# Expert loop: gate and up of expert e+1 ahead of down of expert e, with the weight loads in the same order

### What does this kernel compute?

```python
def expert_ffn(h, expert_idx, gate_w, w_gate, w_up, w_down):
    T, D = h.shape
    A = T * TOP_K
    flat_e = expert_idx.reshape(-1)
    order = jnp.argsort(flat_e)
    sorted_e = flat_e[order]
...
    def run(args):
        xb, e = args
        hid = jax.nn.silu(xb @ w_gate[e]) * (xb @ w_up[e])
        return hid @ w_down[e]

    ys = lax.map(run, (xs, block_expert)).reshape(P, D)
    contrib = ys[dest].astype(jnp.float32) * gate_w.reshape(-1)[order][:, None]
    return jax.ops.segment_sum(contrib, token_sorted, num_segments=T).astype(h.dtype)
...
def reference(x, c, ctx, c_ctx, norm1_g, norm2_g, ada_w, ada_b, w_in, w_out, pool_w, pool_scale,
...
    for l in range(DEPTH):
...
        x = x + g1 * (mix @ w_out[l])
        h2 = modulate(x, norm2_g[l], sh2, sc2).reshape(B_ * L, D_MODEL)
...
        if ctx_out:
...
            y = hier_moe(jnp.concatenate([h2, h2c], axis=0), *moe_args)
            x = x + g2 * y[:B_ * L].reshape(B_, L, D_MODEL)
            ctx = ctx + cg2 * y[B_ * L:].reshape(B_, C, D_MODEL)
        else:
            y = hier_moe(h2, *moe_args)
            x = x + g2 * y.reshape(B_, L, D_MODEL)
    return x
```

### What was edited?

TensorE runs gate and up of e+1, then the hidden transpose of e, the gather's transpose of e+2, and down of e. ScalarE and VectorE are put in the matching order. SyncE queues gate and up of e ahead of down of e-1; the number of loads, their sizes, their slots and the arithmetic stay the same.

```diff
--- before.py
+++ after.py
@@ -432,12 +432,21 @@
                 sp.wait_ge(s_op.h, s_op.at(l, 2 * len(QTL[l])))
                 load_gu(l, 1, 1, s_wgu[1].h)
                 load_dn(l, 1, 1, s_wdn[1].h)
-                with sp.Fori(1, E // 2) as i:
+                sp.wait_ge(s_gu.h, s_gu.at(l, 1))
+                load_gu(l, 2, 0, s_wgu[0].h)
+                sp.wait_ge(s_gu.h, s_gu.at(l, 2))
+                load_gu(l, 3, 1, s_wgu[1].h)
+                sp.wait_ge(s_dn.h, s_dn.at(l, 1))
+                load_dn(l, 2, 0, s_wdn[0].h)
+                with sp.Fori(2, E // 2) as i:
                     for q in range(2):
+
                         sp.wait_ge(s_gu.h, s_gu.at(l, 2 * i + q - 1))
                         load_gu(l, 2 * i + q, q, s_wgu[q].h)
-                        sp.wait_ge(s_dn.h, s_dn.at(l, 2 * i + q - 1))
-                        load_dn(l, 2 * i + q, q, s_wdn[q].h)
+                        sp.wait_ge(s_dn.h, s_dn.at(l, 2 * i + q - 2))
+                        load_dn(l, 2 * i + q - 1, 1 - q, s_wdn[1 - q].h)
+                sp.wait_ge(s_dn.h, s_dn.at(l, E - 2))
+                load_dn(l, E - 1, 1, s_wdn[1].h)
 
                 sp.wait_ge(s_dn.h, s_dn.at(l, E - 1))
                 sp.wait_ge(s_ovi.h, s_ovi.at(l, 1))
@@ -768,32 +777,55 @@
                                      wt[:, w0 + 8192 + j * D + u * 512:w0 + 8192 + j * D + (u + 1) * 512], start=(j == 0), stop=(j == 3))
                     ins.then_inc(s, 1)
 
-                def expert(i, q, last):
+                def enter(i, q):
+
                     e = 2 * i + q
                     pe.wait_ge(s_gtc.h, s_gtc.at(l, e + 1))
                     pe.wait_ge(s_wgu[q].h, s_wgu[q].at(l, 32 * i + 32))
                     gate_up(q, q * SLOT, s_gu.h)
-                    if not last:
-
-                        pe.wait_ge(s_xg[1 - q].h, s_xg[1 - q].at(l, 16 * i + 16 * (q + 1) if q == 1 else 16 * i + 16))
-                        gather_T(1 - q, xg[:, 1 - q], s_gt.h)
+
+                def turn(i, q):
+
+                    e = 2 * i + q
                     pe.wait_ge(s_hid.h, s_hid.at(l, e + 1))
                     hid_T(s_ht.h)
+
+                def fetch(i, q):
+
+                    pe.wait_ge(s_xg[q].h, s_xg[q].at(l, 16 * i + 16))
+                    gather_T(q, xg[:, q], s_gt.h)
+
+                def leave(i, q):
+
+                    e = 2 * i + q
                     pe.wait_ge(s_htc.h, s_htc.at(l, e + 1))
                     pe.wait_ge(s_wdn[q].h, s_wdn[q].at(l, 16 * i + 16))
                     if type(i) is not int or i > 0:
                         pe.wait_ge(s_y.h, s_y.at(l, e - 1))
                     down(q, q * SLOT, s_dn.h)
 
-                pe.wait_ge(s_xg[0].h, s_xg[0].at(l, 16))
-                gather_T(0, xg[:, 0], s_gt.h)
-                expert(0, 0, False)
-                expert(0, 1, False)
-                with pe.Fori(1, E // 2 - 1) as i:
-                    expert(i, 0, False)
-                    expert(i, 1, False)
-                expert(E // 2 - 1, 0, False)
-                expert(E // 2 - 1, 1, True)
+                fetch(0, 0)
+                enter(0, 0)
+                fetch(0, 1)
+
+                def round_(i):
+
+                    enter(i - 1, 1)
+                    turn(i - 1, 0)
+                    fetch(i, 0)
+                    leave(i - 1, 0)
+                    enter(i, 0)
+                    turn(i - 1, 1)
+                    fetch(i, 1)
+                    leave(i - 1, 1)
+                round_(1)
+                with pe.Fori(2, E // 2) as i:
+                    round_(i)
+                enter(E // 2 - 1, 1)
+                turn(E // 2 - 1, 0)
+                leave(E // 2 - 1, 0)
+                turn(E // 2 - 1, 1)
+                leave(E // 2 - 1, 1)
 
                 pe.wait_ge(s_y.h, s_y.at(l, E))
                 pe.wait_ge(s_ovi.h, s_ovi.at(l, 1))
@@ -1026,31 +1058,47 @@
                 def silu(q, s):
                     A(sil[64:128, :], ps[0:64, q, :], ACT.Silu).then_inc(s, 1)
 
-                def expert(i, q, last):
+                def rows_in(i, q):
+
                     e = 2 * i + q
-                    if not last:
-                        act.wait_ge(s_gt.h, s_gt.at(l, e + 2))
-                        if type(i) is not int or i > 0 or q:
-                            act.wait_ge(s_gu.h, s_gu.at(l, e))
-                        evac_hs(1 - q, s_gtc.h)
+                    act.wait_ge(s_gt.h, s_gt.at(l, e + 1))
+                    evac_hs(q, s_gtc.h)
+
+                def gated(i, q, first=False):
+
+                    e = 2 * i + q
                     act.wait_ge(s_gu.h, s_gu.at(l, e + 1))
-                    if type(i) is not int or i > 0 or q:
+                    if not first:
                         act.wait_ge(s_hid.h, s_hid.at(l, e))
                     silu(q, s_sil.h)
+
+                def rows_out(i, q):
+
+                    e = 2 * i + q
                     act.wait_ge(s_dn.h, s_dn.at(l, e + 1))
                     if type(i) is not int or i > 0:
                         act.wait_ge(s_scat[q].h, s_scat[q].at(l, 16 * i))
                     evac_y(q, s_y.h)
 
-                act.wait_ge(s_gt.h, s_gt.at(l, 1))
-                evac_hs(0, s_gtc.h)
-                expert(0, 0, False)
-                expert(0, 1, False)
-                with act.Fori(1, E // 2 - 1) as i:
-                    expert(i, 0, False)
-                    expert(i, 1, False)
-                expert(E // 2 - 1, 0, False)
-                expert(E // 2 - 1, 1, True)
+                rows_in(0, 0)
+                gated(0, 0, True)
+                rows_in(0, 1)
+                gated(0, 1)
+                rows_in(1, 0)
+                rows_out(0, 0)
+                gated(1, 0)
+                rows_in(1, 1)
+                rows_out(0, 1)
+                with act.Fori(2, E // 2) as i:
+                    gated(i - 1, 1)
+                    rows_in(i, 0)
+                    rows_out(i - 1, 0)
+                    gated(i, 0)
+                    rows_in(i, 1)
+                    rows_out(i - 1, 1)
+                gated(E // 2 - 1, 1)
+                rows_out(E // 2 - 1, 0)
+                rows_out(E // 2 - 1, 1)
                 act.wait_ge(s_scat[0].h, s_scat[0].at(l, 16 * E // 2))
                 n_ov = act.value_load(ovi[0:1, 0:1], min_val=0, max_val=NOV[l])
                 with act.Fori(0, NOV[l]) as j:
@@ -1506,22 +1554,31 @@
                 def evac_hT(s):
                     V.tensor_copy(hidT[:], ps[:, 3, 0:256].rearrange("p (j n) -> p j n", j=4)).then_inc(s, 1)
 
-                def expert(i, q):
+                def products(i, q, first=False):
+
                     e = 2 * i + q
                     v.wait_ge(s_sil.h, s_sil.at(l, e + 1))
-                    if type(i) is not int or i > 0 or q:
+                    if not first:
                         v.wait_ge(s_ht.h, s_ht.at(l, e))
                     hidden(q, s_hid.h)
+
+                def turned(i, q, first=False):
+
+                    e = 2 * i + q
                     v.wait_ge(s_ht.h, s_ht.at(l, e + 1))
-                    if type(i) is not int or i > 0 or q:
+                    if not first:
                         v.wait_ge(s_dn.h, s_dn.at(l, e))
                     evac_hT(s_htc.h)
 
-                expert(0, 0)
-                expert(0, 1)
+                products(0, 0, True)
+                turned(0, 0, True)
+                products(0, 1)
+                turned(0, 1)
                 with v.Fori(1, E // 2) as i:
-                    expert(i, 0)
-                    expert(i, 1)
+                    products(i, 0)
+                    turned(i, 0)
+                    products(i, 1)
+                    turned(i, 1)
                 v.wait_ge(s_dn.h, s_dn.at(l, E))
                 v.wait_ge(s_ovi.h, s_ovi.at(l, 1))
                 n_ov = v.value_load(ovi[0:1, 0:1], min_val=0, max_val=NOV[l])
```

### What does the profiler show before the change?

How to read it: one execution, slowest core, us unless ns; L and a number is a source line. 1 busy time by engine, 2 the same in 40 slices (tenths; PEclk the granted TensorE clock), 3 DMA queues, 4 the chain that set the end, 5 groups by cost and what they waited for, 6 DMA issues and landing times.

```text
span 1852.5 us, 17169 instructions
## 1 busy us (share of the span) xinstructions
PE 1459.9 (79%) x6124; PEld 620.3 (33%) x6124; DVE 405.4 (22%) x951; ACT 308.2 (17%) x561; POOL 349.7 (19%) x436
## 2 busy tenths in 40 slices
PE   4999867888488878888887299797588888888883
PEld 1433344545222222222222055554222222222221
DVE  1011377623300000000000312862300000000002
ACT  2002233411011010111110212431111111111111
POOL 2404144000011111111111234410011111111111
PEclk8999976989688898898887699799699899999987
DMA  9788600063399999999995610206399999999991
GB/s 330 256 311 321 250 1 1 2 238 120 118 383 412 416 409 406 407 419 420 417 416 225 240 61 1 91 24 249 159 389 413 408 402 417 415 394 417 418 401 72
DMA packets 96378, 521.06 MB, mean 281 GB/s; under 512 B 15372, under 2 KB 25864, under 8 KB 40272
## 3 DMA queue, kind: packets, MB, share of 16 engines
q1 hardware_dynamic: 80240, 500.19, 67.3%
q0 software_dynamic: 11904, 17.20, 2.7%
q10 hardware_dynamic: 4192, 3.11, 0.6%
HBM read 520.62 MB, written 21.30 MB: 293 GB/s over the span
## 4 chain that ended last, share of the span: by engine, by line
PE 72%; DVE 13%; issue 5%; DMA 5%; ACT 4%; POOL 1%; ACTq 0%; POOLq 0%; SPq 0%; DVEq 0%
PE ps L755 24%; PE ps L767 17%; PE ps L528 5%; PE ps L525 5%; PE ps L718 5%; DMA wt<-in_ada_w 3%; PE ps L748 3%; ACT ar L1027 2%; PE ps L761 2%; PE ps L479 2%; PE ps L582 2%; DVE ar L1507 2%; DVE ar L1504 2%; PE ps L567 1%; DVE wt L1290 1%
## 5 line engine op out<-in xcount | busy, mean ns | idle before, releaser
L755 PE MATMUL ps<-wt,ar 128*64 128x512 f32 x2080 | 464.4, 599 | 2.1 <-ACT ar L1021 2.1
L767 PE MATMUL ps<-wt,ar 128*64 128x512 f32 x1040 | 318.8, 770 | 36.9 <-DVE ar L1507 36.9
L755 PEld LDWEIGHTS ps<-wt,ar 128*64 128x64 f32 x2080 | 153.0, 139 | 302.2 <-issue 300.1
L1503 DVE TENSOR_TENSOR ar<-ar,ps 64x256 f32<-64x256 f32 x65 | 27.5, 423 | 913.7 <-ACT ar L1027 913.7
L767 PEld LDWEIGHTS ps<-wt,ar 128*64 128x64 f32 x1040 | 89.6, 172 | 222.7 <-issue 205.5
L1673 POOL COPY idsc<-ids 128x1 uint32 (+1 forms) x64 | 11.8, 184 | 758.9 <-ACT ar L1024 758.9
L761 PE MATMUL ps<-cf,ar 128*128 128x128 f32 x130 | 35.1, 356 | 145.9 <-DVE ar L1504 145.9
L528 PE MATMUL ps<-ar,wt 128*128 128x512 f32 (+1 forms) x320 | 119.5, 531 | 2.4 <-DVE ar L1128 2.4
L1021 ACT ACTIVATE ar<-ps 128x512 f32<-128x512 f32 x65 | 38.8, 597 | 478.8 <-PE ps L748 478.8
L1024 ACT ACTIVATE ar<-ps 128x512 f32<-128x512 f32 x65 | 38.8, 597 | 458.9 <-PE ps L767 458.9
L525 PE MATMUL ps<-wt,ar 128*128 128x512 f32 x224 | 97.8, 594 | 0.0
(11 more groups left out here) (271 smaller groups left out, 1232.4 us busy)
## 6 DMA issues: line engine op xcount, KB each, us to landing
wt<-in_expert_w_gate SPq DMA_DIRECT2D x65, 2048.0 KB, 9.8
wt<-in_expert_w_up SPq DMA_DIRECT2D x65, 2048.0 KB, 14.4
wt<-in_expert_w_down SPq DMA_DIRECT2D x65, 2048.0 KB, 12.1
wt<-in_ada_w SPq DMA_DIRECT2D x42, 1024.0 KB, 7.1
wt<-in_w_in SPq DMA_DIRECT2D x10, 1024.0 KB, 16.8
wt<-in_w_in SPq DMA_DIRECT2D x4, 2048.0 KB, 16.2
wt<-in_w_out SPq DMA_DIRECT2D x2, 4096.0 KB, 12.9
ar<-in_ada_w SPq DMA_DIRECT2D x6, 1024.0 KB, 16.6
```

Of the source, the lines that this page charges most:

```text
L755: ins = mm(ps[64 * u:64 * u + 64, q, :], hs[:, q, k % 4, 64 * (k // 4):64 * (k // 4) + 64], wt[:, w0 + u * 4096 + k * 512:w0 + u * 4096 + ...
L767: ins = mm(ps[64 * u:64 * u + 64, 4 + q, :], hidT[:, 2 * (j % 2) + j // 2, :], wt[:, w0 + 8192 + j * D + u * 512:w0 + 8192 + j * D + (u + ...
```

### How long did it take before?

| what | value |
|---|---|
| time, median of 3 | 1846.04 us (1844.52 to 1851.88) |
| profiled execution, its own time | 1854.37 us, span 1852.5 us |
| mean granted clock of TensorE | 0.879 |
| PE busy | 1459.9 us (79%) |
| DVE, ACT, POOL busy | 405.4, 308.2, 349.7 us |
| DMA | 521.06 MB, mean 281 GB/s |
| L755 gate and up, 2080 matmuls | 464.4 us, mean 599 ns |
| L767 down, 1040 matmuls | 318.8 us, mean 770 ns, 36.9 us idle before |
| L761 hidden transposes, 130 | 35.1 us, 145.9 us idle before |

### What was expected?

The prediction took the DMA as the bound: 15.7 us an expert, 471 us for 30, plus a 5 us last down, saving 27 us a layer, 50 to 54 us in both, less a little. Forecast 1796 us, range 1760 to 1828.

### Did it help?

Slower: a run takes 2.0% more time than it did.

The changed kernel takes 1879.51 us (median, 1868.33 to 1895.78), the kernel before 1847.26 us (with one run more than in the table above): a ratio of 1.0196, 95% interval 1.0159 to 1.0233. It is slower by 2%, where 1796 us had been forecast. Its profiled execution has a span of 1876.7 us against 1852.5, with a mean granted clock of 0.881 against 0.879.

What follows compares the result with a forecast made beforehand.

Steps and rivals of the forecast that it cites:

- The step that failed: Expert loops: about 12.5 us of TensorE work left against 16.1 us an expert, so only the DMA can set pace.
- The strongest way to a slower kernel: TensorE in the expert loops: clock falls behind waits for weights, 16.2 us an expert again, about 1850 us; slower overall 0.04.
- the rivals: Expert loops: slow clock after weight waits, about 1850 us; or full queue at 456 GB/s, near 1725 us; no separate chances.
- The waits that went: TensorE between gate/up and down: the change takes away most of 2.8 us of waits an expert.
- The DMA's pace: Weight loads in the loops: 421 GB/s, 15.7 us an expert, 471 us for 30; 12 us a layer from the fuller queue.
- The tail: Loop end: only the last down, 5 us, follows the last weights, instead of 19 us; some 14 us a layer.
- The clock: TensorE matmuls: slow-clock loss in down goes; new waits may slow gate and up or down, within 3 us of slack.
- the slack: TensorE in the expert loops: 3 us, said to absorb matmuls slowed by the new waits.
- The overflow expert: Overflow expert: a little, unsized, taken off the 50 to 54 us gain, together with starts.

### Why was the prediction wrong?

**The main cause.** The kernel became 2% slower because the new TensorE order made it wait for the row gather, 202.6 us in the two loops, where it had waited 180.7 us for activation, product and copy. The transposes of e+2's rows were put ahead of down of e, but GpSimd issues the gather of those rows only behind the scatter of e-1, which needs the end of down of e-1. One turn of this ring in the trace takes 17.4 us: 3.9 us from the copy of the result to the gather's issue, 7.4 us until the gather has landed and the transposes start, 0.7 us of transposes and 5.3 us of down, up to the next copy. On average, from the first of these copies to the 30th, an expert took 16.7 us in layer 0 and 16.4 us in layer 1, against 15.9 and 15.7 us before. Over both loops that is 44 us; their start became 6 us longer and their end, from the 30th copy on, 27 us shorter, which leaves the 22 us by which they grew. With the gathers alone issued earlier the changed kernel took 1824.12 us, a ratio of 0.9897 (0.9847 to 0.9948) to before; with the transposes alone moved behind down it took 1818.39 us (0.9864, 0.9815 to 0.9913). In both the wait left the loop. With the load order of before put back into the changed kernel it took 1909.12 us (1.0333), so the new load order was not the loss; and the granted clock between 500 and 980 us was 0.90 before and after the change, so it was not the clock.

**The step that failed.** The prediction said: take the waits between gate/up and down away, 12.5 us of TensorE work is left against 16.1 us an expert, and "only the DMA can then set the pace". It compared the busy time of two engines and did not follow the gather. The diff showed it: `fetch(i, 0)`, the transposes of e+2, stands ahead of `leave(i - 1, 0)`, down of e, while GpSimd's code is not touched. Before, the transposes in that place were those of e+1, whose gather had been issued a whole expert earlier. The order moved one expert ahead for a consumer, and its producer stayed. All pieces of the ring were in the trace of before: a gather landed 6.7 us after its issue, behind a scatter and two index copies of 4 us in all; with 0.7 us of transposes and 5.2 us of down that sums to 16.6 us, more than the 15.9 us that an expert took, and the measured average is 16.7 us. The strongest way to a slower kernel was given as the clock, at about 1850 us; the gather was not among the rivals.

**The waits that went.** That step held: the 144.3 us ahead of the hidden transpose and 36.4 us ahead of down are down to 2 us in the two loops. Hiding them was not a gain, as another dependency took their place on the same engine.

**The DMA's pace.** It was said that with TensorE out of the way the DMA would give 421 GB/s and 15.7 us an expert, so that the last weights of a loop would land 471 us after the first load of expert 2 was issued, 12 us earlier than before. The changed kernel could not show it (398 GB/s late in layer 0). With the gathers early the DMA moved 416 to 420 GB/s in the stretches of 100 us of layer 0's loop, at a busy share of 1.01, and the last weights landed 476.6 us after that first load: 15.9 us for each of 30 experts, against 16.1 us before; in layer 1 it was 15.7 against 15.9 us. The mechanism held, but the term was mis-sized: 6 and 4 us a layer and not 12, as the queue had been nearly full before. The Trainium skill, DMA: Bandwidth & Descriptors, section Specifications, gives 435 GB/s as the fabric's ceiling for the 16 engines; the trace stays 15 GB/s below it: 420 GB/s is the most that stretches of 100 us held.

**The tail.** It was said that only the last down would be left behind the last weights, so that TensorE would end 5 us behind their landing and not 19 us, worth 14 us a layer. With early gathers it ended 7.5 us behind them in layer 0 (982.0 against 974.4 us) and 7.8 us in layer 1, and in the changed kernel 8.1 us in layer 0. The reason stands in the rows: gate and up of expert 31 start only as their weights land, at 964.1 us, and then gate and up take 8.7 us, and two downs with their transposes and copies 4.6 us each. The step held, at 10 to 12 us a layer. Together, without the wait for the gather, the loops of the profiled executions were 18.0 and 14.5 us shorter than before, 32.5 us and not 54; between the medians of that measurement, 1843.18 and 1824.12 us, it was 19 us. Without the ring too the kernel stayed above the 1796 us that had been forecast, at 1824.12 and 1818.39 us.

**The clock.** It was said that the slow stretches of down would go, or move and fit into the slack. They stayed in the changed kernel (down 762 ns a matmul against 770), where a wait of about 3.6 us stood just ahead of the transposes and down. Not every down behind a wait is slow: that at 777.98 us of the kernel before took 3.65 us. With early gathers they moved with the wait: in layer 0 down fell to 598 ns a matmul, from 786 ns, and gate and up rose to 665 from 592. In busy time an expert's gate, up and down went only from 12.1 to 11.8 us, and the granted clock between 500 and 980 us, 0.90 before and after the change, was 0.92. That the wait is what slows the matmuls behind it is read from these rows, and no run tested it alone. By the Trainium skill, TensorE: Matmul & The Clock Gate, section HAM oscillation — how this bites in real kernels, idle time of TensorE is paid for again in slower matmuls; the rows agree in that the matmuls behind the long wait are the slower ones on average in each of the three kernels.

**The overflow expert.** From the end of layer 0's loop to the end of its overflow expert it was 27.0 us before and 31.4 us after. Down of 30, which frees the slot for these weights, now ends 5 us ahead of the loop's end instead of 15, so their load runs beside the last scatters and the overflow gather, which lands 6.5 us after its issue instead of 2.7. The forecast had taken a little off its gain for this expert, which was the right sign; it came to 4 us.

### What carries over to other kernels?

When a change moves a consumer one iteration ahead, list its producers on every engine and follow each ring through them (here result, scatter, gather, transpose, down) before comparing busy times: a ring of small steps on idle engines can be longer than the work of the busy one. Then move the producer too, or put the consumer at the latest place where the one behind still hides it; either gave 1 to 1.4% here, where the half-done reordering lost 2%. A wait that disappears from a profile is a gain only once it is known what stands in its place.

### What did the runs show of the hardware?

The time for a gather to land depends on what else the DMA engines carry. The gather of the overflow expert, about 0.02 MB in the trace, landed in 2.7 us in the kernel before, where the weight loads had just drained, and in 6.5 us in the changed kernel, where they ran beside it. The bytes matter less: the first gather of layer 0, 0.13 MB with no load beside it, landed in 3.1 us, while gathers inside the loops (with the scatters 0.13 MB each on average in layer 0 of the kernel before and 0.08 MB in layer 1) took a median of 6.5 to 7.2 us in all six kernels. The Trainium skill, DMA: Bandwidth & Descriptors, section Anatomy of one DMA — SWDGE (gpsimd) path, gives about 2.0 us plus the bytes at 436 GB/s for a DMA from GpSimd, by my estimate from that page 2.0 us for the 0.02 MB and 2.3 us for the 0.13 MB. The trace lies 0.7 to 0.8 us above it with the queue drained, and far above it beside the weight loads, where the measured 6.5 to 7.2 us decides.

Keeping the load queue full raised the rate only a little: 416 to 420 GB/s in layer 0 with TensorE waiting for weights, against 403 to 421 GB/s in the 40 us stretches of the kernel before from 540 to 980 us, which had a DMA share of 0.99 to 1.01 already. With the new engine order and the load queue in the order of before, where one load holds back those behind it until its slot is free, the engines were 0.94 busy at 373 GB/s from 800 to 900 us; as the ring of the gather slowed that kernel too, how much of this is the queue's is not shown.
